# Layer-norm gain rows loaded and transposed on their own, and two of the four output stores issued by ScalarE

## What was changed

The first of the 11 row loads gets a semaphore of its own (`ln_rows`), and the early transpose takes only its 80 rows. All 125 rows are transposed a second time inside `trig_turn`, and VectorE copies columns 80 to 124 from there, with a signal "all gains" that ScalarE and VectorE wait for at the start of `even`. Each of ScalarE's two last scalings is followed by a store that ScalarE issues itself; SyncE issues the other two.

```diff
     def row_turn():
-        pe.wait_ge(*S.rows.at(0))
-        T.transpose(banks[4][:, 0:125], K.rows[:, :], K.cst[0:125, 0:125]).then_inc(*S.turned.done("rows"))
+        pe.wait_ge(*S.ln_rows.at(0))
+        T.transpose(banks[4][:, 0:80], K.rows[0:80, :], K.cst[0:80, 0:80]).then_inc(*S.turned.done("rows"))
         free[4] = (S.copied_d.at("gains"),)
 
     def trig_turn():
         b = 6
         open_bank(b)
         K.place["trig"] = b
+        pe.wait_ge(*S.rows.at(0))
+        T.transpose(banks[b][:, P:P + 125], K.rows[:, :], K.cst[0:125, 0:125])
         pe.wait_ge(*S.trig.at("posf"))
...
     def out_halves(name, k0, groups=(0, 1), gain=None):
         for g in groups:
             act.wait_ge(*S.turned.at(("o", name, g)))
-            if gain:
-                act.wait_ge(*S.copied_d.at("subln"))
...
     def even():
+        act.wait_ge(*S.copied_d.at("all gains"))
         x_squares("e", "f0", (0, 1))
...
     def row_loads():
 
-        for a, b, src in ((0, 80, D["ln_gains"].rearrange("l j (k p) -> (l j k) p", p=P)),
-                          (80, 88, D["norm_mix_2"].rearrange("l (k p) -> (l k) p", p=P)),
+        E.dma_start(K.rows[0:80, :], D["ln_gains"].rearrange("l j (k p) -> (l j k) p", p=P)).then_inc(*S.ln_rows.done(0, step=16))
+        for a, b, src in ((80, 88, D["norm_mix_2"].rearrange("l (k p) -> (l k) p", p=P)),
...
     for n in range(2):
         act.wait_ge(*S.final.at((0, n)))
-        E.activation(K.O[:, 0, 512 * n:512 * n + 512], K.O[:, 0, 512 * n:512 * n + 512], ACT.Copy,
-                     scale=K.stat(("y", "end"), 2)[:, 0:1]).then_inc(*S.normed_a.done(("end", n)))
+        cs = slice(512 * n, 512 * n + 512)
+        E.activation(K.O[:, 0, cs], K.O[:, 0, cs], ACT.Copy, scale=K.stat(("y", "end"), 2)[:, 0:1]).then_inc(*S.normed_a.done(("end", n)))
+        act.wait_ge(*S.normed_a.at(("end", n)))
+        E.dma_start(D["out"].rearrange("b (t p) d -> t p (b d)", p=P)[0][:, cs], K.O[:, 0, cs]).then_inc(*S.out[0].done(n, step=16))
...
     def preamble():
         dve.wait_ge(*S.turned.at("rows"))
-        V.tensor_copy(K.gcol[:, :], banks[4][:, 0:125]).then_inc(*S.copied_d.done("gains"))
-        dve.wait_ge(*S.copied_d.at("gains"))
-        V.tensor_scalar(K.gain(124), K.gain(124), 1.0 - LAM_INIT, None, ALU.mult).then_inc(*S.copied_d.done("subln"))
+        V.tensor_copy(K.gcol[:, 0:80], banks[4][:, 0:80]).then_inc(*S.copied_d.done("gains"))
...
         dve.wait_ge(*S.turned.at("trig"))
+        V.tensor_copy(K.gcol[:, 80:124], bank[:, P + 80:P + 124])
+        V.tensor_scalar(K.gain(124), bank[:, P + 124:P + 125], 1.0 - LAM_INIT, None, ALU.mult).then_inc(*S.copied_d.done("all gains"))
...
     def even():
+        dve.wait_ge(*S.copied_d.at("all gains"))
         for p in pieces("kv00"):
...
     for n in range(2):
-        for t in range(2):
-            cs = slice(512 * n, 512 * n + 512)
-            sp.wait_ge(*(S.normed_d if t else S.normed_a).at(("end", n)))
-            Q.dma_start(D["out"].rearrange("b (t p) d -> t p (b d)", p=P)[t][:, cs], K.O[:, t, cs]).then_inc(*S.out[t].done(n, step=16))
+        cs = slice(512 * n, 512 * n + 512)
+        sp.wait_ge(*S.normed_d.at(("end", n)))
+        Q.dma_start(D["out"].rearrange("b (t p) d -> t p (b d)", p=P)[1][:, cs], K.O[:, 1, cs]).then_inc(*S.out[1].done(n, step=16))
```

More of the change, by code:

```diff
@@ L105 @@
 )
-DMAS = ("x00", "x01", "x10", "x11", "cst", "masks", "rows", "sm", "bl", "w0", "w1", "w2", "w3", "w4", "mem", "rel", "al0", "al1", "cl", "ka", "km",
+DMAS = ("x00", "x01", "x10", "x11", "cst", "masks", "ln_rows", "rows", "sm", "bl", "w0", "w1", "w2", "w3", "w4", "mem", "rel", "al0", "al1", "cl", "ka", "km",
         "sp0", "sp1", "sp2", "sp3", "tab0", "tab1", "gf", "cum", "dec", "out0", "out1")
@@ L132, in __init__ @@
         S.loaded = tuple(s[f"w{i}"] for i in range(NRAW))
-        S.masks, S.cst, S.rows, S.sm, S.bl, S.mem, S.rel, S.cl, S.gf, S.cum, S.dec = (
-            s[n] for n in ("masks", "cst", "rows", "sm", "bl", "mem", "rel", "cl", "gf", "cum", "dec"))
+        S.masks, S.cst, S.ln_rows, S.rows, S.sm, S.bl, S.mem, S.rel, S.cl, S.gf, S.cum, S.dec = (
+            s[n] for n in ("masks", "cst", "ln_rows", "rows", "sm", "bl", "mem", "rel", "cl", "gf", "cum", "dec"))
         S.alibi = (s["al0"], s["al1"])
```

## The program it belongs to

```python
def rms_norm(x, g):
    xf = x.astype(jnp.float32)
    y = xf * lax.rsqrt(jnp.mean(xf * xf, axis=-1, keepdims=True) + RMS_EPS)
    return (y * g.astype(jnp.float32)).astype(x.dtype)

def first_block(x, mem, positions, ln_gains, ffn1_w_in, ...):
    cos, sin = rope_tables(positions)
    for layer in range(DEPTH):          # 2
        g = ln_gains[layer]             # five gains of 1024 for each layer
        x = x + 0.5 * swiglu(rms_norm(x, g[0]), ffn1_w_in[layer], ffn1_w_out[layer])
        h = rms_norm(x, g[1])
        if layer % 2 == 0:
            ...                         # even_mixer: forgetting and differential attention
            # uses even_qk_gains, even_subln_gain
        else:
            ...                         # odd_mixer: short convolution and banded attention
            # uses odd_conv_w, odd_qk_gains
        x = x + mixed
        x = x + memory_cross_attention(rms_norm(x, g[2]), rms_norm(mem, g[3]), ..., x_qk_gains[layer], ...)
        x = x + 0.5 * swiglu(rms_norm(x, g[4]), ffn2_w_in[layer], ffn2_w_out[layer])
    return x

def second_block(x, ...):               # one layer: two attentions, a state space model, gates,
    ...                                 # and x + square(relu(h @ w_ff1)) @ w_ff2
    # uses norm_mix, norm_ffn, d_skip; lam_re, lam_im and log_step set the state's decay
    return rms_norm_2(x, norm_final)
```

## Baseline

| | |
|---|---|
| median of 3 runs | 1711.18 us |
| profiled execution, its own time | 1707.74 us |
| its span | 1706.3 us |
| PE, DVE, ACT, POOL busy | 97%, 66%, 50%, 15% |
| chain that ended last, share of PE | 86% |
| first x transposes on PE (L486) wait for | the identity in `cst`, until 5.31 us |
| first product on PE | 11.55 us |
| step from product to product in the chain, up to 17.0 us / from 18.2 us | 0.43 us / 0.23 us |
| longest wait of PE after 12 us | 11.5 us, one time, at L522 for DVE |
| last additions of DVE into x end | 1697.4 us |
| store to landing, four stores | 2.1 to 2.7 us |
| VectorE's two scalings of O (L2384), in all | 0.88 us, from 1701.42 us |

### One profiled run, no edit

One profiled execution on the slowest core, in us unless ns is written; L12 is line 12 of the kernel. 1 busy time (PEld: TensorE's weight loads), 2 busy tenths in 40 slices (PEclk: granted clock), 3 DMA queues, 4 the chain that ended last, 5 costly groups with the idle time before them and its releaser, 6 DMA issues.

```text
span 1706.3 us, 21319 instructions
## 1 busy us (share of the span) xinstructions
PE 1660.5 (97%) x8135; PEld 1377.4 (81%) x8135; DVE 1118.5 (66%) x1759; ACT 851.5 (50%) x1290; POOL 250.1 (15%) x349
## 2 busy tenths in 40 slices
PE   7999997999999999999999999999999999999997
PEld 6888875778888888888889888888898778788886
DVE  5766788767556556555685675655568887765555
ACT  5555545455554445444545454544444445554443
POOL 2399713000000000000000000000044432100000
PEclk9999998999999999999999999999999999999999
DMA  8566754434356555655654443555574434555552
GB/s 269 180 211 203 226 162 147 137 124 159 117 181 194 176 186 184 186 186 187 206 162 148 152 156 124 181 189 186 186 232 139 135 119 137 176 173 190 185 183 97
DMA packets 185208, 293.04 MB, mean 172 GB/s; under 512 B 13487, under 2 KB 106194, under 8 KB 184210
## 3 DMA queue, kind: packets, MB, share of 16 engines
q1 hardware_dynamic: 180544, 275.33, 50.3%
q0 software_dynamic: 4368, 16.29, 3.1%
q10 hardware_dynamic: 194, 0.06, 0.0%
HBM read 286.12 MB, written 5.25 MB: 171 GB/s over the span
## 4 chain that ended last, share of the span: by engine, by line
PE 86%; DVE 8%; ACT 3%; issue 2%; POOL 1%; DMA 0%; ACTq 0%; DVEq 0%; POOLq 0%
PE b L421 26%; PE b L423 25%; PE b L422 25%; DVE wlo L1513 2%; PE b L574 2%; ACT whi L1009 2%; PE b L486 1%; PE b L537 1%; PE b L550 1%; PE b L782 1%; PE b L798 1%; PE b L522 1%; PE b L496 1%; PE b L919 1%; DVE x L1716 1%
## 5 line engine op out<-in xcount | busy, mean ns | idle before, releaser
L1513 DVE TENSOR_TENSOR wlo<-raw,whi 128x1024 fp32r<-128x1024 f32 x522 | 655.8, 1259 | 477.5 <-ACT whi L1009 476.7
L1009 ACT ACTIVATE whi<-raw 128x1024 fp32r<-128x1024 f32 x522 | 549.5, 1055 | 592.1 <-PE b L423 590.9
L421 PE MATMUL b<-whi,hT 128*128 128x512 f32 (+1 forms) x1184 | 469.4, 396 | 4.3 <-DVE wlo L1513 1.7
L423 PE MATMUL b<-whi,hT 128*128 128x512 f32 (+1 forms) x1184 | 459.6, 388 | 0.0
L422 PE MATMUL b<-wlo,hT 128*128 128x512 f32 (+1 forms) x1184 | 458.8, 388 | 0.0
L421 PEld LDWEIGHTS b<-whi,hT 128*128 128x128 f32 x1184 | 223.3, 189 | 57.8 <-issue 9.7
L421 PE MATMUL b<-whi,oT 128*128 128x512 f32 x672 | 265.0, 394 | 0.5 <-ACT R L1443 0.3
L423 PE MATMUL b<-whi,oT 128*128 128x512 f32 x672 | 261.9, 390 | 0.0
L422 PE MATMUL b<-wlo,oT 128*128 128x512 f32 x672 | 261.5, 389 | 0.0
L423 PEld LDWEIGHTS b<-whi,hT 128*128 128x128 f32 x1184 | 223.1, 188 | 46.9
L422 PEld LDWEIGHTS b<-wlo,hT 128*128 128x128 f32 x1184 | 223.4, 189 | 42.3 <-issue 0.5
(11 more groups left out here) (299 smaller groups left out, 1771.4 us busy)
## 6 DMA issues: line engine op xcount, KB each, us to landing
raw<-in_ffn_w_in SPq DMA_DIRECT2D x352, 256.0 KB, 3.0
raw<-in_ffn_w_out SPq DMA_DIRECT2D x88, 512.0 KB, 3.3
raw<-in_w_ff SPq DMA_DIRECT2D x64, 512.0 KB, 3.3
raw<-in_w_in SPq DMA_DIRECT2D x40, 512.0 KB, 3.6
raw<-in_x_w_kv SPq DMA_DIRECT2D x32, 512.0 KB, 3.5
raw<-in_even_w_in SPq DMA_DIRECT2D x24, 512.0 KB, 4.1
raw<-in_odd_w_in SPq DMA_DIRECT2D x24, 512.0 KB, 3.8
raw<-in_x_w_q SPq DMA_DIRECT2D x16, 512.0 KB, 3.9
```

The lines of the kernel that those rows point to most:

```text
L421: T.matmul(out, ah, bh, start=start, stop=False, skip_group_check=skip)
L423: return T.matmul(out, al, bh, start=False, stop=stop, skip_group_check=skip)
L1009: E.activation(K.whi[j % NSPLIT][:, 0:n], K.raw[j % NRAW][:, 0:n], ACT.Copy).then_inc(*S.whi.done(j))
L1513: V.tensor_tensor(K.wlo[j % NSPLIT][:, 0:n], K.raw[j % NRAW][:, 0:n], K.whi[j % NSPLIT][:, 0:n].bitcast(F32), ALU.subtract).then_inc(*S.wl ...
```

## A guess before measuring

TensorE, 97% busy, was taken to bound the kernel. Gains of 1.0 us at the start and 0.1 to 0.2 us at the end, less 0.1 us, made 1.1 us off 1711.18: 1710.1 us, within 1708.0 to 1711.9.

## Measured

Run time stayed within half a per cent, down by 0.13%.

The changed kernel takes 1707.78 us (median of 22 runs, 1703.13 to 1708.77); the kernel before takes 1709.70 us (median of 22 runs, 1708.05 to 1711.22). The ratio is 0.9987, with a 95% interval from 0.9981 to 0.9993: about 2 us, or 0.13%, faster. The median before of only three runs, 1711.18 us, was 1.5 us high.

What follows compares the result with a forecast made beforehand.

Steps and rivals of the forecast that it cites:

- The base: Whole kernel: the forecast took its gain off a time before the change of 1711.18 us.
- When the first product starts: Kernel start, TensorE: first product at about 10.2 us in place of 11.55 us, 1.3 us earlier.
- How much of it is kept: First products: 0.7 us saved if the fast rate still begins near 17 us, 1.3 if it moves along; counted 1.0.
- The end: Last stores: ScalarE's second issue starts near 1703.3 us against 1703.5 us before, saving 0.1 to 0.2 us.
- The fear that ScalarE's issue would hold its second scaling for too long: Last stores: held 0.5 us longer than a SyncE issue took, with the early gain shrinking to nothing, about 1711.7 us.
- The second transpose and VectorE's two small operations: First feed-forward: these added operations cost 0.1 us.
- TensorE's long wait for VectorE: Near 270 us: the 11.5 us wait hangs on work behind TensorE's own results, moves along and absorbs nothing.

## Looking back

### Why the prediction was wrong

The change made the kernel 1.9 us faster at the medians (1709.70 to 1707.78 us, ratio 0.9987, 0.9981 to 0.9993). The main cause is the release of the early transpose of the gains: before, TensorE waited for the last of eleven row loads, which landed at 8.50 us, and the first product followed at 11.55 us. After, it needs only the load issued first. With the change in full and the wait for all eleven loads put back alone, the first product was at 12.09 us again and the kernel took 1709.45 us, against 1709.69 us before and 1707.52 us for the changed kernel: 1.9 us come and go with that one wait. All 33 runs of the changed kernel took 1708.87 us or less, and ten of the eleven with the wait put back 1709.21 us or more.

The prediction was 1710.1 us, in a range from 1708.0 to 1711.9 us; the time fell just under it. The direction held, and so did the mechanism of the early start; the base and the size of the gain did not. Step by step:

- **The base.** It took 1.1 us off 1711.18 us, the median of three runs. Over 22 runs the kernel before takes 1709.70 us. With the same 1.1 us off that would be 1708.6 us. This alone is 1.5 us, more than the error in the gain itself.
- **When the first product starts.** It said about 10.2 us, 1.3 us earlier, with the split of the first weight slot as what ends last. That held: 10.09 us in the first trace, behind a ScalarE split at 6.89 us, with the gains copied by 6.62 us (about 7.3 us was forecast). Over four traces of kernels whose transpose waits for the first load alone (early starts) the mean is 10.45 us, and over four traces of kernels where it waits for all eleven (late starts) it is 11.92 us, so the step is 1.47 us. The trace that the prediction was read from has the earliest of the late starts: its last row load landed at 8.50 us, those of the others at 8.9 to 9.3 us. In the early ones the first product follows the start of that split by 3.20 us each time (6.89 and 10.09, 7.36 and 10.56, 7.40 and 10.60).
- **How much of it is kept.** This step failed. It feared that the short steps between products would still begin near 17 us of the span, so that 1.3 us of slow products would buy only 0.7 us, and counted 1.0 us. The products do begin at half rate, 0.43 us apart against 0.23 us, but the change of rate came at 14.3 us in the first trace of the changed kernel and behind 17.0 us in that of the kernel before. The product behind the next transposes starts at 18.05 us on the mean of the four late starts and at 16.56 us on that of the four early ones: 1.49 us. So on the mean all of the 1.47 us was kept, and 1.0 us was 0.5 us too little. The late ones range from 17.60 to 18.67 us and the early ones from 15.84 to 17.26 us, so the mean is good to some tenths only: within the same kernel the fast steps began at 14.3 us once and near 16 us once, by luck. Ten extra transposes in the gap ahead of the first product left the time at 1707.90 us and brought the fast steps no earlier (14.5 us). The Trainium skill, page "TensorE: Matmul & The Clock Gate", section "Part 1: The HAM clock gate", gives 426.7 ns and 215.7 ns between matmuls of 512 columns at the two levels of 1.2 and 2.4 GHz. The traces agree for the slow one (0.43 us) and show 0.23 us, a little more, for the fast one.
- **The end.** The two stores issued by ScalarE were put at 0.1 to 0.2 us; from ScalarE's first scaling to the end of the span it is 4.94 us before and 4.70 us after, so 0.24 us. With the stores moved alone the kernel took 1710.03 us against 1709.62 us, a ratio of 1.0005 (0.9996 to 1.0014), where 0.24 us can't be seen, though it lies within the interval. The fear that ScalarE's issue would hold its second scaling for too long didn't come true: it held it 0.45 us, and the last issue still ended 0.26 us sooner.
- **What was not seen at all.** VectorE had a gap of 0.51 us between the last squares and the first operation of the last norm, on the path to the end. It is 0.16 us after the change. The prediction had no term for these 0.35 us, and no reading of the diff gives one: with a single two-column copy added to the kernel before, in the first feed-forward, the gap is 0.16 us as well.

What it foresaw of the rest held. The second transpose and VectorE's two small operations cost 0.14 us (VectorE's lead over the kernel before falls from 2.30 us near 44 us to 2.16 us near 97 us; 0.1 us was forecast). TensorE's long wait for VectorE, which it put near 270 us, runs from 282.2 to 293.6 us in the kernel before. In the first pair of traces it moved along, 11.46 us long before and 11.55 us after, and took nothing back. But its length isn't fixed: it was 13.8 us in the second trace of the changed kernel, where six small VectorE operations took about 2 us each, against two in the first.

The sum is then 1.47 + 0.24 + 0.35 - 0.14 = 1.9 us, as the medians say. Agreement to a tenth is luck, as the first term alone is good to some tenths. With the wait for all eleven loads put back, the other three terms should have left 0.45 us of the gain, and the medians left 0.24 us, in an interval of 1.5 us to either side. The profiled pair alone, 4.5 us apart, would have misled: of them about 2.5 us stand at the first addition into x near 197 us, 1.3 us come between there and 380 us, where the kernel before had a slow stretch of TensorE's clock near 345 us that the changed one was spared, 0.4 us from the shorter gap and 0.2 us from the stores.

What stays open: the slow stretch near 345 us is in all four traces with the late start and in one of four with the early start. That is too few to say whether the start or chance decides it. Three of the four early starts also gain 0.3 to 0.6 us more by 204 us, for which no cause was sought. And what draws the small VectorE operations near 280 us out to some 2 us wasn't tested: each lies beside a long operation of GpSimd, in all eight traces, but no run leaves those out.

### What to carry to other kernels

At the start of a kernel, a wait on a semaphore that several loads share lasts until the last issue has landed; give the rows that are needed first their own load and semaphore, and look at what ends last next (here the last row load landed at 8.5 to 9.3 us, and the first weight slot at 6.9 to 7.4 us), for the gain ends there. For a change of a tenth of a per cent, take the base from many runs and put terms on several traces of each kind: two traces of the same kernel differed here by 4.1 us, 2.3 us of it through a longer wait for VectorE and 0.9 us behind that wait, where the clock stayed at half for longer, while the step from the first weight split to the first product (3.20 us) and the end behind ScalarE's first scaling (4.69 to 4.70 us with the stores split, 4.93 to 4.94 us without) repeated within 0.01 us. Splitting the last stores over two queues is worth only what the queue of issues overhangs, here 0.24 us.

### What the runs showed of the hardware that was not expected

- One more instruction in VectorE's stream removed 0.35 us of idle time some 1600 us later (0.40 us of "issue" in the chain became 0.04 us). All six traces with one VectorE operation more than the kernel before had the short gap, and both with the same number had the long one. This looks like a fixed place in the instruction stream, which the added operation moves the last norm away from; the traces don't show what happens there. The Trainium skill, page "Runtime: NRT & Kernel Launch", section "Instruction fetch mechanics", says that an engine's instructions are refilled in blocks of 256 and that the cost of crossing from one to the next is mostly hidden. Whether this gap is such a crossing no run here shows.
- TensorE's rate at the start isn't in the granted clock of the windows: from 14 to 17 us the kernel before has 1.00 there, while its products are 0.43 us apart, the rate of 1.2 GHz. At the start the steps between the products tell the clock, and the column does not.
- VectorE operations of 128x16 elements that take 0.18 us took 1.8 to 2.3 us near 280 us while GpSimd ran operations of 128x1024 elements. Two of twelve did in one trace of the changed kernel and six in the other, whose wait of TensorE for VectorE was 2.3 us longer. That GpSimd's operations are the cause is not shown.
- During a wait of TensorE of 11.5 to 13.9 us for VectorE the clock fell to half, and the first transposes and products behind it ran at half as well. In the kernel before the wait ends at 293.6 us; the granted clock is 1.00 from 270 to 280 us, 0.86 from 280 to 290 us and 0.63 from 290 to 300 us, in the same columns as above:

```profile
290.00:300.00 10.00, 6.36 (x29) 5.80 (x30) 9.82 (x19) 6.05 (x14) 2.30 (x1) 0.63 0.30 99
```
